# Dummy matmuls in TensorE's fixed waits, and part of a linear recurrence moved from VectorE to ScalarE and PSUM

## The edit

In waits of TensorE that the program knows of, `idle_work` issues matmuls of the constant `ones` on the constant table `cst` (128 x 256 float32) into a PSUM bank that nobody reads then: in the norms (three after the statistics, two to five after the spread), in the layer norm (four), in the router and ahead of the first expert (12 and 16, and smaller numbers), and at the end (six).

In the recurrence, the first tap of the short convolution moves from VectorE to ScalarE (into `xc`), the square of `a` moves from VectorE to ScalarE, the copies of the last states move to ScalarE, and the product `i * xc` moves to an earlier place on VectorE (`gated`). The first states `h0` are copied to PSUM, and the product with them is written to PSUM. In layer 0, `finish_mod` moves from ahead of `decay` to the end of the branch.

```diff
+            def idle_work(bank, n):
+                for _ in range(n):
+                    e.matmul(ps[bank][:, 0:2 * P], ones[:], cst[:, 0:2 * P], start=True, stop=True)
-            def norm(n):
+            def norm(n, before=3, after=2, bank=7):
                 stat(ab, {i: (sq_ready, NT * n + i + 1) for i in range(NT)}, N_BANK[n])
+                idle_work(bank, before)
                 e.wait_ge(rcp_ready, (1, 3, 4, 6, 7)[n])
                 spread_lanes(rstd, rstd_done, N_BANK[n])
+                idle_work(bank, after)
...
                 spread_lanes(rstd, rstd_done, VAR_BANK)
+                idle_work(7, 4)
                 plain(b + BB, b + BB + 2, v, lambda k: (ln_silu, NT * l + k + 1))
...
-                norm(2 * l + 1)
+                norm(2 * l + 1, 3, 2 if l == 0 else 5)
...
             to_tokens(2, 0, NT).then_inc(r_pe, 1)
+            idle_work(0, IDLE_SLOTS)          # 12
             e.wait_ge(r_dve, 3)
...
             mm.then_inc(r_pe, 1)
+            idle_work(1, IDLE_ROWS)           # 16
             e.wait_ge(routed, 1)
...
             scatter(end, 1, NGL)
+            idle_work(0, 6)
             e.wait_ge(acc_done, end * 8)
-            norm(4)
+            norm(4, 3, 0, 0)
...
         # ScalarE, short_in
+                    if i == 0:
+                        e.wait_ge(spread, PIECES * (l + 1))
+                        e.wait_ge(pad_ready, 2 * (l + 1))
+                    high(c + RING)
+                    e.wait_ge(evac_done, evac_n(c))
+                    pr, sa = seg(xrp, i, PR, 0)
+                    w, b0 = col("rgw", l, i), col("rgb", l, i)
+                    e.activation(xc[:, i, 0:TP], pr, ACT.Identity, scale=w, bias=b0)
+                    e.activation(samples(xc[:, i, :]), sa, ACT.Identity, scale=w, bias=b0).then_inc(xc_first, 1)
...
+                    if j == 4:
+                        e.wait_ge(rg_in, l + 1)
+                        e.wait_ge(rg_exp, (NT + 1) * l + NT)
+                        e.activation(xc[:], ab[:], ACT.Square).then_inc(rg_exp, 1)
...
+                e.wait_ge(scanned, l + 1)
+                e.activation(hlast[:, :, 0], xc[:, :, TP - 1], ACT.Copy)
+                e.activation(hlast[:, :, 1:], samples8(xc)[:, :, :, TS - 1], ACT.Copy).then_inc(st_ready, 1)
...
         # VectorE
+                def gated():
+                    e.wait_ge(rg_sig, 2 * NT * (l + 1))
+                    e.tensor_tensor(flat(bb), flat(bb), flat(xc), ALU.mult).then_inc(rg_in, 1)
                 def decay():
-                    e.wait_ge(rg_exp, l + 1)
-                    link(e.tensor_tensor(flat(bb), flat(bb), flat(xc), ALU.mult))
-                    link(e.tensor_tensor(flat(xc), flat(ab), flat(ab), ALU.mult))
+                    e.wait_ge(rg_exp, (NT + 1) * (l + 1))
                     e.scalar_tensor_tensor(out=flat(th), in0=flat(xc), scalar=1.0, in1=flat(th), op0=ALU.add,
                                            op1=ALU.mult).then_inc(rg_sq, 1)
                 def recur():
                     e.wait_ge(rg_root, l + 1)
+                    e.wait_ge(rg_in, l + 1)
+                    h0 = ps[6][:, 0:NT * NB]
+                    h9 = ps[6][:, NT * NB:2 * NT * NB].rearrange("p (i b) -> p i b", b=NB)
+                    e.tensor_copy(h0, cv("h0", l, NT * NB)).then_inc(dve_c, 1)
+                    links[0] += 1
                     link(e.tensor_tensor(flat(bb), flat(bb), flat(th), ALU.mult))
                     first = lambda buf: samples8(buf)[:, :, :, 0]
-                    h9 = hlast[:, :, 1:]
-                    link(e.tensor_tensor(h9, first(ab), cv("h0", l, NT * NB).rearrange("p (i b) -> p i b", b=NB),
-                                         ALU.mult))
+                    link(e.tensor_tensor(h9, first(ab), h0.rearrange("p (i b) -> p i b", b=NB), ALU.mult))
                     link(e.tensor_tensor(first(bb), first(bb), h9, ALU.add))
...
-                    link(e.tensor_tensor_scan(flat(xc), flat(ab), flat(bb), 0.0, ALU.mult, ALU.add))
-                    e.tensor_copy(hlast[:, :, 0], xc[:, :, TP - 1])
-                    e.tensor_copy(hlast[:, :, 1:], samples8(xc)[:, :, :, TS - 1]).then_inc(st_ready, 1)
+                    e.tensor_tensor_scan(flat(xc), flat(ab), flat(bb), 0.0, ALU.mult, ALU.add).then_inc(scanned, 1)
+                    e.wait_ge(scanned, l + 1)
...
-                    conv_pair(l, 3, {1: summed(10), 12: summed(11), 21: summed(12), 28: summed(13)})
-                    finish_mod(0, 2 * NT, 48)
+                    conv_pair(l, 3, {1: summed(10), 12: summed(11), 16: gated, 21: summed(12), 28: summed(13)})
                     decay()
...
                         q_parts(h)
+                    finish_mod(0, 2 * NT, 48)
                 else:
-                    conv_pair(l, 2, {1: summed(7), 16: summed(8), 24: summed(9)})
+                    conv_pair(l, 2, {1: summed(7), 16: summed(8), 20: gated, 24: summed(9)})
```

More of the change, by code:

```diff
@@ L95 @@
 TT = (128, 128, 64)
+IDLE_SLOTS, IDLE_ROWS = 12, 16
 _COL = {}
@@ L309, in build @@
         rg_exp = sem("rg_exp")
+        rg_in = sem("rg_in")
+        scanned = sem("scanned")
+        xc_first = sem("xc_first")
         rg_sq = sem("rg_sq")
@@ L416, in build @@
         PIECES = NT // 2 + 1
-        CONVS = NT * (KC + 2 * KR)
+        CONVS = NT * (KC + 2 * (KR - 1))
         R_SEL, R_P, R_T, R_W, R_C, R_N, R_BASE = 0, 24, 48, 64, 88, 112, 144
@@ L754, in _ @@
             e.wait_ge(csil_ready, 1)
-            norm(0)
+            norm(0, 0, 0)
             e.wait_ge(pick2_ready, 5)
@@ L759, in _ @@
                 turn(slot)
+            idle_work(7, 3)
             xs = (xn_hi, xn_lo)
@@ L862, in _ @@
                 mm = e.matmul(ps[0][32 * j:32 * j + 32, 0:T], csil[:, k, :], hn[:, k, :], start=k < 4, stop=k >= 4)
+                if k < NT - 1:
+                    e.matmul(ps[7][:, 0:P], ones[:], cst[:, 0:P], start=True, stop=True)
             mm.then_inc(r_pe, 1)
@@ L881, in _ @@
             to_tokens(1, 0, NT).then_inc(r_pe, 1)
+            idle_work(0, 2)
             e.wait_ge(r_dve, 2)
@@ L900, in _ @@
             mm.then_inc(r_pe, 1)
+            idle_work(1, 2)
             e.wait_ge(r_dve, 4)
@@ L1098, in _ @@
                         evac(b + j, sga[:, j - GA, :], ACT.Sigmoid)
-                    high(b + j + RING)
+                    if not XR <= j < GA:
+                        high(b + j + RING)
                     if l == 0:
@@ L1127, in _ @@
                         e.activation(th[:, i, :], ab[:, i, :], ACT.Tanh, scale=sp8[:, l, i:i + 1])
-                        ins = e.activation(ab[:, i, :], ab[:, i, :], ACT.Exp, scale=sp8[:, l, i:i + 1])
-                    if j == 3:
-                        ins.then_inc(rg_exp, 1)
+                        e.activation(ab[:, i, :], ab[:, i, :], ACT.Exp, scale=sp8[:, l, i:i + 1]).then_inc(rg_exp, 1)
                     evac(b + GB + j, sgb[:, j, :], ACT.Copy)
@@ L1155, in _ @@
                     e.activation(q_hi[:, 4 * h:4 * h + 4, :], gy[:, 4 * h:4 * h + 4, :], ACT.Copy).then_inc(q_high, 1)
+                e.wait_ge(st_ready, 2 * l + 2)
                 for j in range(5):
@@ L1326, in _, with tap @@
             conv_n = [0]
-            def tap(out, src, w, b, k, acc, lag):
+            def tap(out, src, w, b, k, acc, lag, start=None):
                 if k == 0:
@@ L1334, in tap @@
                 else:
-                    e.wait_ge(conv_step, conv_n[0] - (lag - 1))
-                    ins = e.scalar_tensor_tensor(out=out, in0=src, scalar=w, in1=acc, op0=ALU.mult, op1=ALU.add)
+                    e.wait_ge(conv_step, conv_n[0] - (min(lag, 2) - 1 if start is not None else lag - 1))
+                    ins = e.scalar_tensor_tensor(out=out, in0=src, scalar=w, in1=acc if start is None else start,
+                                                 op0=ALU.mult, op1=ALU.add)
                 ins.then_inc(conv_step, 1)
@@ L1359, in short_pair @@
             def short_pair(l, p):
-                e.wait_ge(evac_done, evac_n(C_LAYER[l] + XR + 2 * p + 1))
-                for k in range(KR):
+                e.wait_ge(xc_first, NT * l + 2 * p + 2)
+                for k in range(1, KR):
                     for i in (2 * p, 2 * p + 1):
@@ L1366, in short_pair @@
                         acc = ps[7][:, (i % 2) * TP:(i % 2 + 1) * TP]
-                        tap(acc if k < KR - 1 else xc[:, i, 0:TP], pr, w, b, k, acc, 4)
+                        tap(acc if k < KR - 1 else xc[:, i, 0:TP], pr, w, b, k, acc, 4,
+                            xc[:, i, 0:TP] if k == 1 else None)
                         acc = ps[6][:, i * NB * TS:(i + 1) * NB * TS].rearrange("p (b t) -> p b t", b=NB)
-                        tap(acc if k < KR - 1 else samples(xc[:, i, :]), sa, w, b, k, acc, 4)
+                        tap(acc if k < KR - 1 else samples(xc[:, i, :]), sa, w, b, k, acc, 4,
+                            samples(xc[:, i, :]) if k == 1 else None)
                 e.wait_ge(conv_step, conv_n[0])
```

## What the kernel has to compute

```
hn   = rmsnorm(x, g1) * (1 + sc1) + sh1
xr, yr, ga, gb, gate_a, gate_b = split(hn @ w_in)
xc   = causal_conv(xr, width 4) + bias                       # short convolution
r, i = sigmoid(xc @ wa + ba), sigmoid(xc @ wx + bx)          # block-diagonal
a    = exp(-8 * r * softplus(-lam))
b    = sqrt(1 - a*a) * (i * xc);  b[:, 0] += a[:, 0] * h0    # h0: first states
h[t] = a[t] * h[t-1] + b[t]                                  # recurrence
ya   = (gelu(yr) * h) @ w_branch_a
v    = silu(layernorm(causal_conv(ga * sigmoid(gb), width 31)))
yb   = v @ w_branch_b + bias
x    = x + (1 + g1m) * ((sigmoid(gate_a) * ya + sigmoid(gate_b) * yb) @ w_out)
hn2  = rmsnorm(x, g2) * (1 + sc2) + sh2
x    = x + (1 + g2m) * (swiglu(hn2) in layer 0, top-2-of-8 experts in layer 1)
y    = rmsnorm(x, final_g);   last states h[-1] are outputs too
```

## Baseline

| what | us |
|---|---|
| time before, median of 3 runs (1363.37 to 1367.88) | 1363.78 |
| the profiled execution's own time | 1364.18 |
| its span in the trace | 1362.2 |
| TensorE matmul busy (93% of the span) | 1269.6 |
| VectorE busy (61%) | 833.6 |
| ScalarE busy (31%) | 416.3 |
| GpSimd busy (30%) | 402.8 |

### One profiled run, no edit

How to read it: one execution, slowest core, us unless ns; L and a number is a source line. 1 busy time by engine, 2 the same in 40 slices (tenths; PEclk the granted TensorE clock), 3 DMA queues, 4 the chain that set the end, 5 groups by cost and what they waited for, 6 DMA issues and landing times.

```text
span 1362.2 us, 28607 instructions
## 1 busy us (share of the span) xinstructions
PE 1269.6 (93%) x12158; PEld 1001.9 (74%) x12158; DVE 833.6 (61%) x1887; ACT 416.3 (31%) x688; POOL 402.8 (30%) x189
## 2 busy tenths in 40 slices
PE   4999999999999999999999979995899999999995
PEld 2799889889799998997999968894354545455452
DVE  2499999386544444334999984866144654256346
ACT  3433474452433333334334734533100000000001
POOL 0299879700000000002999895000100000000000
PEclk9999999999999999998999989997899999999997
DMA  9776534536386665431544334268399999999971
GB/s 384 311 284 258 186 96 135 175 108 236 145 349 248 248 247 218 149 130 61 179 148 140 95 109 175 93 263 339 151 410 420 421 422 421 422 419 414 395 324 40
DMA packets 54248, 332.68 MB, mean 244 GB/s; under 512 B 6544, under 2 KB 8208, under 8 KB 36592
## 3 DMA queue, kind: packets, MB, share of 16 engines
q1 hardware_dynamic: 52560, 326.36, 62.1%
q0 software_dynamic: 1200, 3.28, 0.7%
q10 hardware_dynamic: 368, 1.31, 0.2%
HBM read 325.80 MB, written 5.13 MB: 243 GB/s over the span
## 4 chain that ended last, share of the span: by engine, by line
PE 68%; DVE 18%; POOL 5%; DMA 4%; ACT 2%; issue 2%; SPq 0%; DVEq 0%; ACTq 0%; POOLq 0%
PE ps L927 16%; PE ps L653 11%; PE ps L655 11%; PE ps L654 11%; PE ps L956 8%; DVE ps L1336 6%; POOL wlo L567 3%; PE ps L697 3%; PE ps L720 2%; PE ps L918 2%; POOL prod L587 2%; DVE wlo L1264 2%; DMA gbuf<-in_moe 2%; DMA token_rows<-hn_tok 1%; PE ps L680 1%
## 5 line engine op out<-in xcount | busy, mean ns | idle before, releaser
L653 PE MATMUL ps<-xn_hi,whi 128*128 128x320 f32 x1168 | 369.8, 317 | 16.5 <-POOL wlo L567 15.0
L655 PE MATMUL ps<-xn_hi,wlo 128*128 128x320 f32 x1168 | 362.0, 310 | 0.0
L654 PE MATMUL ps<-xn_lo,whi 128*128 128x320 f32 x1168 | 361.8, 310 | 0.0
L567 POOL TENSOR_TENSOR wlo<-raw,whi 128x1024 fp32r<-128x1024 f32 x100 | 263.1, 2648 | 90.8 <-ACT whi L991 90.5
L991 ACT ACTIVATE whi<-raw 128x1024 fp32r<-128x1024 f32 x192 | 202.1, 1058 | 198.2 <-PE ps L655 128.2
L653 PEld LDWEIGHTS ps<-xn_hi,whi 128*128 128x128 f32 x1168 | 220.4, 189 | 27.6 <-POOL wlo L567 17.9
L654 PEld LDWEIGHTS ps<-xn_lo,whi 128*128 128x128 f32 x1168 | 220.5, 189 | 1.0
L655 PEld LDWEIGHTS ps<-xn_hi,wlo 128*128 128x128 f32 x1168 | 220.3, 189 | 0.0
L1264 DVE TENSOR_TENSOR wlo<-raw,whi 128x1024 fp32r<-128x1024 f32 x92 | 112.3, 1222 | 139.4 <-ACT whi L991 129.1
L1336 DVE SCALAR_TENSOR_TENSOR ps<-upad,cols,ps 128x256 f32<-128x256 f32 x464 | 186.2, 487 | 0.0
L927 PE MATMUL ps<-gbuf,xg 128*32 128x352 f32 x1536 | 120.7, 471 | 9.1 <-DVE xg L1731 6.2
(11 more groups left out here) (275 smaller groups left out, 1643.1 us busy)
## 6 DMA issues: line engine op xcount, KB each, us to landing
raw<-in_stream SPq DMA_DIRECT2D x210, 512.0 KB, 3.9
gbuf<-in_moe SPq DMA_DIRECT2D x36, 1408.0 KB, 15.1
dbuf<-in_moe SPq DMA_DIRECT2D x36, 1408.0 KB, 15.5
ubuf<-in_moe SPq DMA_DIRECT2D x36, 1408.0 KB, 17.4
ada<-in_ada SPq DMA_DIRECT2D x24, 2048.0 KB, 9.3
out_cc<-packed SPq DMA_DIRECT2D x2, 1080.0 KB, 9.0
wrg<-in_wrg SPq DMA_DIRECT2D x2, 1024.0 KB, 21.2
cc_stage<-in_cc SPq DMA_DIRECT2D x2, 960.0 KB, 7.6
```

The lines of the kernel that those rows point to most:

```text
L567: e.tensor_tensor(wlo[:, s, :], raw[:, s, :], whi[:, s, :].bitcast(F32), ALU.subtract).then_inc(lo_pool, 1)
L653: e.matmul(out, w[0], x2[0], start=start, stop=False)
L654: e.matmul(out, w[0], x2[1], start=False, stop=False)
L655: return e.matmul(out, w[1], x2[0], start=False, stop=stop)
```

## Forecast, written ahead of the run

TensorE, busy for 93% of the span, was taken as the bound, so only its waits and half-clock work could be won: 7 + 3 + 3 + 5 + 2.5 + 0.7, or 21 us, giving 1343 us (1332 to 1353).

## Measured

Slower: a run takes 1.2% more time than it did.

The change made the kernel slower: 1381.78 us (median of 4 runs, 1378.45 to 1387.48) against 1363.62 us for the kernel before (median of 4), a ratio of 1.0125 (95% interval 1.0103 to 1.0146). The profiled execution took 1378.45 us and spans 1376.6 us, 14.4 us more than before. TensorE's mean granted clock rose from 0.970 to 0.984, and its matmul busy time from 1269.6 to 1301.7 us, of which 38.9 us are dummies (35.5 us in `idle_work`, 3.4 us between the router's matmuls); so the loss is not one of clock.

A forecast was written before the change was run, and what follows sets the result against it.

The forecast's parts named there:

- VectorE loses the 5.53 us square and much of its small strided operations: Layer 1's recurrence: VectorE sheds the square and much small strided work, one such operation taking 2.91 us for 64 elements.
- About 7 of those 10.4 us: Layer 1's recurrence: about 7 us won from TensorE's waits of 7.9 us for GpSimd's `wlo` and 2.5 us for `q_lo`.
- 3 us more from a faster clock: Layer 1's recurrence: 3 us gained as TensorE's granted clock, 0.74 there, rises.
- "3 us" in layer 0: Layer 0: smaller TensorE waits of the same kind as in layer 1's recurrence, 3 us to win.
- 5 + 2.5 + 0.7 us: Dummies give full-clock starts: 5 us over norms and layer norms, 2.5 us at the first expert, 0.7 us in last spread.
- My strongest way to a slower kernel: Half-clock dummies outlast short waits and ScalarE, waiting for `gated` and the scan, delays `whi`: near 1372 us; slower had 0.04.

## Afterwards

### Why the prediction was wrong

I predicted 1343 us (1332 to 1353), and faster with a chance of 0.92. The kernel takes 1381.78 us against 1363.62 us, 1.25% slower.

- **The main cause.** The first tap of the short convolution went from VectorE to ScalarE, which writes its result to SBUF. Before, the running sum lay in PSUM. The second tap therefore reads two tensors from SBUF, and beside a busy GpSimd such an instruction of VectorE was held: most of the late ones took 2.4 to 3.1 us in place of 0.28 to 0.49, and one took 19.47 us and ended 0.3 us after GpSimd fell idle. The 32 of them took 59.3 us (40.6 + 18.7), where 32 taps of the same sizes with the sum in PSUM took 12.0 us. Putting this tap back alone brought the kernel to 1361.42 us against 1365.27 us for the kernel before, measured beside it (ratio 0.9965, 0.9945 to 0.9985). Putting one running sum into SBUF in the kernel before, with nothing else changed, took 1390.82 us, 1.81% more (1.51 to 2.12). Both sides of the cause are shown by a run.
- **The step that failed.** I summed "VectorE loses the 5.53 us square and much of its small strided operations", and took VectorE to have less work. I even wrote that the small operations are slow beside a busy GpSimd, and did not ask which of the changed instructions would now have that form. The tap's new operand stood in the diff. The Trainium skill, "SBUF — State Buffer", section "Who interferes with whom", says that a VectorE instruction with two SBUF inputs contends with a GpSimd instruction that reads SBUF, and that one with at most one SBUF input does not, outside the 2-port modes. By that rule the tap slows down, and the trace agrees: 1.25 us for four taps with the sum in PSUM, up to 20.26 us with it in SBUF.
- **"About 7 of those 10.4 us" that TensorE waited in the recurrence of layer 1: none came.** With the tap back, TensorE's wait for `wlo` in layer 1 was 12.4 us against 11.4 before (690 to 850 us in both). The operations on 64 elements fell from 2.91 to 0.29 us once an input lay in PSUM, as the change meant. But the product of `decay` (`xc` and `th`) still has two SBUF inputs and now starts among taps, ahead of a long run of GpSimd's work. It took 15.98 us in place of 4.89; in the kernel that also leaves out the dummies between the router's matmuls, the next such product took 20.65 us. By the traces, what the square and the small operations gave was lost there; no run frees these products. The "3 us more from a faster clock" did not come either: with the tap back the granted clock from 800 to 820 us was 0.74, as before.
- **"3 us" in layer 0** were 1.2 us: with the tap back and no dummies, the layer norm's matmuls start at 264.73 us in place of 265.97, and 0.7 us of that lead was there at the first matmuls after the first norm (34.67 in place of 35.36).
- **"5 + 2.5 + 0.7 us" from the dummies** had the mechanism right and the size wrong. In the changed kernel the matmuls behind them ran at a granted clock of 1.00 (after a norm 4.44 us in place of 5.94, the first expert's product 14.41 in place of 16.45, the last spread 0.81 in place of 1.45). With the tap back, they were worth 2.3 us by the medians with and without them (1361.42 and 1363.71 us, not clear of the noise), and 4.9 us once those between the router's matmuls were left out (1358.78 us); there the last spread ran at a granted clock of 0.50 all the same (1.27 us). Three things were not in my sum. After the layer norm TensorE runs ahead of VectorE, which sets the pace there: TensorE's longest wait for `xn_lo` grew from 0.8 to 2.3 us. The dummies between the router's matmuls stretched these from about 3 to 8.2 us, and the token rows were written 4.8 us later after the norm. And the sixteen dummies ahead of the first expert ended at 979.55 us, 2.1 us after the first part of its data was ready at 977.48. Whether the weight stream keeps what a faster first expert wins is not settled: from the first expert to the last scatter the traces show 381.2 us before, 379.0 in the changed kernel, 381.4 with the tap back, and 377.4 without the router's dummies as well.
- **My strongest way to a slower kernel**, dummies at half clock and a late ScalarE, was not it. The six dummies at the end did take 4.54 us at a granted clock of 0.63, but once the tap is back the kernel is no slower with the dummies than without; and no wait for ScalarE's `whi` is among TensorE's waits from 690 to 850 us.

What stays open: that GpSimd holds the instruction is read from the times in the traces, where the long ones end with or just after a gapless run of GpSimd; taking GpSimd's work away was not tried. Why an instruction is sometimes let in after one GpSimd instruction and sometimes only after eight is not known.

### What to carry to other kernels

When an operation moves to another engine, look at where its result now lies and at every instruction that reads it: an operand that leaves PSUM for SBUF can make its reader wait for GpSimd, whatever the reader's own size. Count, for each VectorE instruction beside a busy GpSimd, the inputs that lie in SBUF; in these kernels the taps with one of them in PSUM were not held (0.27 to 0.51 us each). Dummy matmuls paid here where TensorE next set the pace and where they ended before the data came; they do not belong between small matmuls that run side by side.

### What the runs showed of the hardware

- A VectorE instruction with two SBUF inputs is mostly held to the end of one GpSimd instruction, 2.4 to 3.1 us each here, but it can be held over many. VectorE's tap began at 707.70 us and was held over eight GpSimd instructions in a row, to 727.17 us; in the kernel with only the sum in SBUF the longest took 16.97 us, over seven.
- A 128x128 matmul between 128x32 ones costs more than its own time: 0.42 us each for the seven dummies is 2.9 us, but the eight router matmuls went from 2.62 to 8.2 us. The Trainium skill, "TensorEngine Tiling (Array Packing)", section "Key Properties", says that a change of the tiling mode drains TensorE and that tiles of one mode work in parallel; the starts 1.07 us apart agree, though no run separates the drain from the lost overlap.
